# Gate and up chunks in banks of their own, hidden products on 128 partitions, and VectorE first on the scattered sums

### What is the reference?

```python
# h: (B, 512, 1024); idx: the 64 tokens that each of the 16 experts chose, g: their weights
xs = jax.vmap(lambda hb, ib: hb[ib])(h, idx)
a = jnp.einsum('becd,edf->becf', xs, w_gate)
u = jnp.einsum('becd,edf->becf', xs, w_up)
ye = jnp.einsum('becf,efd->becd', jax.nn.silu(a) * u, w_down) * g[..., None].astype(h.dtype)
y2 = jax.vmap(lambda ib, yb: jnp.zeros((L, D), yb.dtype).at[ib.reshape(-1)].add(yb.reshape(-1, D)))(idx, ye)
...
x = x + g2 * rmsnorm(y2, post_norm2[li])
```

### What was edited?

The gate products of chunks 0 and 1 share bank 0 (lower and upper 64 partitions), those of chunks 2 and 3 bank 1; the up products lie likewise in banks 2 and 3. `silu` is two activations on 128 partitions for each expert instead of four on 64, and `hidden` two products instead of four; `turn` waits for one of them. In the down products the halves of the turned values are taken in the other order. In a middle pair one scattered sum is added between the two products of `hidden`, where before there were two among four. Behind the last pair VectorE's `gated` waits for the scatter alone, and ScalarE's square waits for that product (it was the other way round); `result` waits for both.

```diff
--- TensorE
-                        def products(w, order, odd):
+                        def products(w, up):
                             for k in range(2):
-                                for n in order:
-                                    if last and e2 == 1 and (q, k, n, odd) == (0, 0, 3, 0):
+                                for n in range(4):
+                                    if last and e2 == 1 and (q, k, n, up) == (0, 0, 2, 1):
                                         pe.wait_ge(S["a_hdt"], 2 * jm + 4)
-                                    rows = slice(CAP, P) if n % 2 != odd else slice(0, CAP)
-                                    x = mm(B[n][rows, :], xst[:, 2 * q + k, CAP * e2:CAP * (e2 + 1)],
+                                    rows = slice(CAP, P) if n % 2 else slice(0, CAP)
+                                    x = mm(B[2 * up + n // 2][rows, :], xst[:, 2 * q + k, CAP * e2:CAP * (e2 + 1)],
                                            w[:, k, n * CH:(n + 1) * CH],
                                            start=(q == 0 and k == 0), stop=(q == 3 and k == 1))
                             x.then_inc(S["p_gu"], 1)
-                        products(wg, (0, 1, 2, 3), 0)
+                        products(wg, 0)
...
-                        products(ring_tile("u", 4 * e2 + q).rearrange("p (k n) -> p k n", k=2), (1, 0, 3, 2), 1)
+                        products(ring_tile("u", 4 * e2 + q).rearrange("p (k n) -> p k n", k=2), 1)
                 def turn(e2, m):
-                    pe.wait_ge(S["v_hid"], 8 * jm + 8 + 4 * e2 + 2 * m + 2)
+                    pe.wait_ge(S["v_hid"], 4 * jm + 4 + 2 * e2 + m + 1)
...
-                        at = 0 if q % 2 else CAP
+                        at = CAP if q % 2 else 0
--- ScalarE
                 def silu(e2):
                     act.wait_ge(S["p_gu"], 16 * j + 8 * e2 + 7)
-                    for n in range(4):
-                        o, i = (slice(CAP, P), slice(0, CAP)) if n % 2 == 0 else (slice(0, CAP), slice(CAP, P))
-                        a.activation(sil[o, n // 2, :], B[n][i, :], ACT.Silu).then_inc(S["a_sil"], 1)
+                    for m in range(2):
+                        a.activation(sil[:, m, :], B[m][:, :], ACT.Silu).then_inc(S["a_sil"], 1)
...
-                act.wait_ge(S["p_sca"], 8 * (NPAIR - 1) + n + 1)
+                act.wait_ge(S["v_yacc"], 8 * (NPAIR - 1) + n + 1)
                 a.activation(sil[:, half, :], B[SCATTER_BANK[n]][:, :], ACT.Square,
--- VectorE
-                def hidden(e2, n):
-                    if n == 0:
+                def hidden(e2, m):
+                    if m == 0:
                         dve.wait_ge(S["p_gu"], 16 * jm + 16 + 8 * e2 + 8)
-                    dve.wait_ge(S["a_sil"], 8 * jm + 8 + 4 * e2 + n + 1)
-                    o = slice(CAP, P) if n % 2 == 0 else slice(0, CAP)
-                    v.tensor_tensor(hid[o, n // 2, :], sil[o, n // 2, :], B[n][o, :], ALU.mult).then_inc(S["v_hid"], 1)
+                    dve.wait_ge(S["a_sil"], 4 * jm + 4 + 2 * e2 + m + 1)
+                    v.tensor_tensor(hid[:, m, :], sil[:, m, :], B[2 + m][:, :], ALU.mult).then_inc(S["v_hid"], 1)
...
                 hidden(0, 0)
+                if not first:
+                    scattered(jm, 0)
                 hidden(0, 1)
-                if first:
-                    hidden(0, 2)
-                    hidden(0, 3)
-                else:
-                    scattered(jm, 0)
-                    hidden(0, 2)
-                    scattered(jm, 1)
-                    hidden(0, 3)
-                    for n in range(2, 2 * NLT):
+                if not first:
+                    for n in range(1, 2 * NLT):
                         scattered(jm, n)
...
             def gated(c):
                 for half in range(2):
                     n, h = 2 * c + half, slice(half * CH, (half + 1) * CH)
-                    dve.wait_ge(S["a_sy"], 2 * NLT + n + 1)
-                    link(v.tensor_tensor(y3[:, c, h], B[SCATTER_BANK[n]][:, :], g2p[:, h], ALU.mult))
+                    dve.wait_ge(S["p_sca"], 8 * (NPAIR - 1) + n + 1)
+                    v.tensor_tensor(y3[:, c, h], B[SCATTER_BANK[n]][:, :], g2p[:, h], ALU.mult).then_inc(S["v_yacc"], 1)
             def result(c):
+                dve.wait_ge(S["v_yacc"], 8 * (NPAIR - 1) + 2 * c + 2)
                 dve.wait_ge(S["a_fsd"], c + 1)
```

More of the change, by code:

```diff
@@ L2088, in expert_pair @@
                     selection(jm + 2)
-                for n in range(4):
-                    hidden(1, n)
+                for m in range(2):
+                    hidden(1, m)
                 turned_hidden(0)
```

### Where does the old version spend its time?

The page is one execution under the profiler, slowest core; times in us unless marked ns, Lnnn a source line. Parts: engine busy times, 40 slices in busy tenths (PEclk is TensorE's granted clock), DMA queues, the critical chain, the costliest instruction groups (busy, mean ns, idle before and its releaser), DMA issues.

```text
span 1323.9 us, 12966 instructions
## 1 busy us (share of the span) xinstructions
PE 1202.8 (91%) x5278; PEld 499.7 (38%) x5278; DVE 351.4 (27%) x632; ACT 189.4 (14%) x394; POOL 30.1 (2%) x56
## 2 busy tenths in 40 slices
PE   5999999999989999998989798898979898897986
PEld 1444454654444353342324234232423422242322
DVE  3775829345450110210201111020102102010213
ACT  2510020034421011010101001010200101010012
POOL 2000020000000001000000000000000000000000
PEclk9999999999999999999999999999999999999999
DMA  9965410306269999999999999999999999999993
GB/s 347 385 230 227 143 64 0 128 1 244 76 266 372 410 430 427 427 427 429 430 428 428 429 429 428 428 428 428 429 430 428 428 429 430 428 428 427 427 428 164
DMA packets 44777, 455.57 MB, mean 344 GB/s; under 512 B 6192, under 2 KB 6304, under 8 KB 16970
## 3 DMA queue, kind: packets, MB, share of 16 engines
q1 hardware_dynamic: 44098, 454.95, 82.3%
q10 hardware_dynamic: 264, 0.11, 0.0%
q0 software_dynamic: 384, 0.07, 0.0%
HBM read 453.02 MB, written 2.10 MB: 344 GB/s over the span
## 4 chain that ended last, share of the span: by engine, by line
PE 60%; DMA 31%; DVE 5%; ACT 2%; issue 1%; POOL 0%; DVEq 0%; ACTq 0%; POOLq 0%
DMA ring<-in_w_exp_up 28%; PE B L1175 15%; PE B L1142 11%; PE B L721 6%; PE B L958 4%; PE B L1080 4%; PE B L842 3%; DMA ring<-in_w_exp_down 3%; PE B L900 2%; PE B L1236 2%; PE B L771 2%; DVE moe L2068 1%; PE B L1157 1%; DVE yacc L2059 1%; PE B L932 1%
## 5 line engine op out<-in xcount | busy, mean ns | idle before, releaser
L1142 PE MATMUL B<-ring,moe 128*64 128x512 f32 x2032 | 455.3, 596 | 76.1 <-DMA ring<-in_w_exp_up 42.1
L1142 PEld LDWEIGHTS B<-ring,moe 128*64 128x64 f32 x2032 | 139.2, 137 | 384.9 <-issue 246.2
L2068 DVE TENSOR_TENSOR moe<-moe,B 64x512 f32<-64x512 f32 x64 | 43.8, 684 | 699.9 <-PE B L1142 698.6
L1175 PE MATMUL B<-ring,moe 128*64 128x512 f32 x1008 | 221.2, 594 | 4.6 <-DMA ring<-in_w_exp_down 4.5
L1175 PEld LDWEIGHTS B<-ring,moe 128*64 128x64 f32 x1008 | 71.0, 137 | 142.9 <-issue 138.1
L1474 ACT ACTIVATE moe<-B 64x512 f32<-64x512 f32 x64 | 37.8, 591 | 413.9 <-PE B L1142 412.7
L721 PE MATMUL B<-ring 128*128 128x512 f32 x192 | 83.6, 594 | 0.0
L1236 PE MATMUL B<-moe 128*128 128x512 f32 x112 | 56.7, 618 | 4.5 <-DVE yacc L2059 4.1
L1080 PE MATMUL B<-moe,xl 128*128 128x128 f32 x448 | 55.0, 281 | 0.0
L1484 ACT ACTIVATE moe<-B 64x512 f32<-64x512 f32 x31 | 18.3, 591 | 251.8 <-PE B L1175 251.4
L1080 PEld LDWEIGHTS B<-moe,xl 128*128 128x128 f32 x448 | 53.9, 196 | 0.0
(11 more groups left out here) (344 smaller groups left out, 793.6 us busy)
## 6 DMA issues: line engine op xcount, KB each, us to landing
ring<-in_w_exp_up SPq DMA_DIRECT2D x64, 2048.0 KB, 31.8
ring<-in_w_exp_gate SPq DMA_DIRECT2D x63, 2048.0 KB, 30.4
ring<-in_w_exp_down SPq DMA_DIRECT2D x63, 2048.0 KB, 34.5
ring<-in_w_in SPq DMA_DIRECT2D x6, 2048.0 KB, 8.6
ring<-in_w_mod SPq DMA_DIRECT2D x10, 1024.0 KB, 7.7
ring<-in_w_mod SPq DMA_DIRECT2D x4, 2048.0 KB, 12.5
fr<-in_w_mod SPq DMA_DIRECT2D x6, 1024.0 KB, 9.2
ring<-in_w_out SPq DMA_DIRECT2D x2, 2048.0 KB, 8.3
```

The costliest lines, as they stand in the source:

```text
L1142: x = mm(B[n][rows, :], xst[:, 2 * q + k, CAP * e2:CAP * (e2 + 1)], w[:, k, n * CH:(n + 1) * CH], start=(q == 0 and k == 0), stop=(q == 3 ...
L1175: x = mm(B[bank][CAP * half:CAP * (half + 1), :], src[:, q // 2, k * P + at:k * P + at + CAP], wd[:, k, half * CH:(half + 1) * CH], start= ...
L2068: v.tensor_tensor(hid[o, n // 2, :], sil[o, n // 2, :], B[n][o, :], ALU.mult).then_inc(S["v_hid"], 1)
```

### How long did it take before?

| what | value |
|---|---|
| median of 3 runs | 1326.19 us |
| profiled execution, its own time | 1325.95 us |
| its span in the trace | 1323.9 us |
| TensorE matmuls busy | 1202.8 us, 91% |
| VectorE busy | 351.4 us, 27% |
| ScalarE busy | 189.4 us, 14% |
| expert weights and the rest, read from HBM | 453.02 MB |
| chain that ended last | PE 60%, DMA 31%, DVE 5%, ACT 2% |

### Did it help?

About level: a run takes 0.23% less time than it did.

The changed kernel takes 1321.97 us (median of 14 runs, 1321.10 to 1323.83) against 1325.02 us of the kernel before (14 runs, 1323.78 to 1326.41): a ratio of 0.9977, 95% interval [0.997, 0.9984], which is 3.05 us off, between 2.1 and 4.0. It is faster by a little over 0.2%.

A forecast was written before the change was run, and what follows sets the result against it. The prediction took the expert weight stream, some 429 GB/s and near its ceiling, to set the pace from about 400 us. It summed 1326.2 - 1.2 (first pair) - 1.2 (tail) = 1323.8 us, range 1322.4 to 1325.3.

The forecast's parts named there:

- The weights set the pace in the middle pairs: Middle pairs, from about 400 us: TensorE waits 76.1 us for weights, so shorter activations or products there bring nothing.
- The first pair is worth 1.2 us: First pair's hidden stage: down products start about 1.4 us sooner, and the end moves by an estimated 1.2 us.
- the hole: Weight stream between 435 and 445 us, behind the four hidden products: 380 and 357 GB/s against 429, losing 1.4 us.
- The end is worth 1.2 us: Tail, scattered sums of the last pair: with VectorE ahead of ScalarE's square, 1.2 us comes off.
- VectorE is busy from the first reciprocal on: Tail: VectorE has work from the reciprocal to the end, so its earlier start takes 1.2 us off.
- The move of the reciprocal: Tail: fourth product ends at 1311.0, so the reciprocal starts near 1311.05 us instead of 1312.30.
- the squares are done before each reciprocal needs them: Tail: ScalarE's squares, now behind VectorE's products, still finish before each reciprocal needs them; no separate size given.
- Two chunks in one bank cost TensorE nothing: Gate and up products: sharing a bank should not slow TensorE; down products already do so at 0.219 us against 0.224.
- the feared 1650 us: Gate and up products: bank halves stop overlapping, tile about 7 us instead of 3.5; slower by over 0.2% given 0.07.
- The starting point, 1326.19 us: Whole kernel before the change: the time, written 1326.2 in the sum, from which both savings were subtracted.
- The forecast gain of 2.4 us: Whole kernel: 1.2 us from the first pair and 1.2 us from the tail, from 1326.2 to 1323.8 us.

### Why the direction was right and the time was missed

The gain comes from two places. The larger is the end: with VectorE ahead of ScalarE on the scattered sums, the stretch from the first scatter to the last instruction takes 15.4 to 15.6 us instead of 17.2 to 17.3, about 1.8 us less. The other is the first expert's hidden stage, ahead of which the stream of weights has no backlog: there two products instead of four free the ring sooner, worth about 1.3 us by the traces and 0.8 to 1.7 us by the times. The time was missed on two terms of the sum, its starting point and the size of the end.

- **The weights set the pace in the middle pairs, so shorter stages there bring nothing.** Right. With 4.41 us of idle work on VectorE put into the first expert's hidden stage of each of the six middle pairs the kernel took 1322.34 us, against 1321.97 without; TensorE's waits for weights ahead of the gate and up products fell from 82.6 to 47.8 us. No run put idle work into the last pair; there TensorE waits 1.33 us for its first tile of down weights before the change and 1.34 behind it, so the trace shows no gain there either. In the changed kernel the stream ran at 427 to 429 GB/s from 448 to 1248 us. The Trainium skill, page "DMA: Bandwidth & Descriptors", section "Where 436 GB/s comes from", puts the ceiling of the 16 ports at 435 GB/s; these windows agree with that, as they stay a little under it. The same section has loads from HBM bound at about 358 GB/s. The stream measured here, with one core running, lies well above that.
- **The first pair is worth 1.2 us.** Right in place; the size is known only roughly. The down products start 1.38 us sooner, the hole (380 and 357 GB/s) closed to 426 and 419, and with the old order put back at the end alone the changed kernel took 1324.12 us, against 1325.81 of the kernel before. The 4.41 us of idle work that cost nothing measurable in six pairs cost 5.6 us in the first pair alone (1327.92 against 1322.34). The 1.3 us is a mean over profiles that differ by up to 2 us; those of before and of the changed kernel alone show none of it (908.01 and 908.47 us from the first gate product to the first scatter of the end).
- **The end is worth 1.2 us, and VectorE is busy from the first reciprocal on.** This step failed in its size: it measured 1.8. The move of the reciprocal was as forecast, 5.68 to 4.50 us after the first scatter, 1.2 us (1.3 in the three other kernels with the new end). What was left out lies behind it. The diff also takes away VectorE's wait on its own semaphore behind every product: two products take 1.28 us instead of 1.41, and from the start of such a pair to the reciprocal 1.20 instead of 1.45 us, twice 0.25; no run took this wait away by itself. That the squares are done before each reciprocal needs them missed for the last one, which gives back 0.3 of these 0.5 us, as it now waits for ScalarE, whose squares come last (0.21 us idle). The other 0.3 us lie behind VectorE's last instruction: from its end to the end of the span 1321.1 - 1318.51 = 2.59 us instead of 1323.9 - 1320.98 = 2.92. The last two output writes are issued 1317.87 - 1316.71 = 1.16 us behind the third one instead of 1320.35 - 1319.49 = 0.86, so they queue less behind it; that this is the cause is argued from the two traces, not tried. 1.2 + 0.2 + 0.3 = 1.7 in this pair of profiles.
- **Two chunks in one bank cost TensorE nothing.** Right: 0.224 us for a gate or up product before and after, so the feared 1650 us, for two halves of a bank that no longer overlap, didn't come near. The Trainium skill, page "PSUM — Partial Sum Buffer", section "PSUM bank collisions raise a hardware error", says that column tiles may write disjoint partitions of one bank at the same time; the unchanged 0.224 us agrees. The same section counts VectorE and ScalarE reading one bank on the same partitions at once as a collision; no run here tried that, and both orders of this kernel let the second reader wait for the first.
- **The starting point, 1326.19 us.** This failed too, and by more than the end did: the median of before over 14 runs is 1325.02, 1.2 us less. The 1326.19 was a median of three runs of a kernel whose 14 runs lie between 1323.78 and 1326.41, and whose median over 30 later runs was 1325.81; a base from three runs was not known to within 1.2 us. The forecast gain of 2.4 us lies within the measured 2.1 to 4.0; from 1325.02 it would have given 1322.6. The miss of 1.8 us is this 1.2 and the 0.6 of the end.

### What carries over to other kernels?

Where a stream of weights sets the pace, ask where it has no backlog: at its start, and behind its last tile. At the start a delay reached the end nearly in full (the next load 6.7 us later, the kernel 5.6 us longer), and 4.41 us in each of six middle rounds turned into fewer waits; two runs with one added instruction, in the first round and in the later ones, show which is which. At the end, where two engines read the same sums, let the one with the longer chain go first, and count what the waits on an engine's own semaphore cost. When a forecast is a fraction of a per cent, take its base from many runs (1326.19 us in three, 1325.02 in 14), and look at the granted clock of two profiles before their spans are compared.

### What did the runs show of the hardware that was not expected?

Behind equally short waits of TensorE in the first pair its granted clock fell to half in one profile and not in another, and where it fell the stream lost more. With the end alone changed, and so the old four products, TensorE waited 1.50 and 0.68 us in the first hidden stage, as before the change (1.50 and 0.69), but in this profile the granted clock fell behind them; the windows of that kernel:

```profile
430.00:435.00 5.00, 2.82 (x14) 1.48 (x12) 4.19 (x8) 1.00 (x2) 0.00 (x0) 0.88 1.00 426
435.00:440.00 5.00, 5.00 (x20) 1.53 (x18) 0.08 (x1) 0.19 (x1) 0.00 (x0) 0.78 0.67 288
440.00:445.00 5.00, 5.00 (x26) 1.64 (x24) 0.00 (x0) 0.00 (x0) 0.00 (x0) 1.00 0.91 321
```

The next load went out 439.53 - 397.16 = 42.37 us after the first gate product instead of 439.36 - 398.61 = 40.75, and the hole in the stream was deeper, 288 and 321 GB/s against 380 and 357 before. In the three profiles that have the new stage and no idle work in the first pair the clock stayed whole there. How often the kernel before falls into this, and so how much of the first pair's 1.3 us is a clock that no longer falls, stays open.

The clocks of the single runs hint that it is a good part. Over the whole span the 30 later runs of before were granted 0.995 to 0.998, the 14 of the changed kernel 0.997 to 0.999, and a lower clock goes with a longer time: before took 1324.55 us on average in its five runs at 0.998 and 1327.6 in its two at 0.995. At 0.999 the kernel with the end alone changed took 1322.24 us (4 of 11 runs), only 0.4 more than the changed kernel's 1321.88 (7 of 14). These are few runs of different sessions, and where the clock fell in a run without a trace is not known.

With idle work in the six middle pairs the clock fell there as well (0.65 and 0.67 in two windows of 5 us of one such stage, 0.984 over the whole span) and cost nothing measurable (1322.34 against 1321.97 us), as TensorE had waits for weights to make it up from.
